# One phase for layer A's projection and prompt attention in place of two

## The chip, the cores and the metric

The kernel runs on one core of one Trainium2 chip. The core has five engines with instruction streams of their own: TensorE (PE in the profile; PEld is its loading of weights), VectorE (DVE), ScalarE (ACT), GpSimd (POOL) and SyncE (SP), which here only issues transfers. Sixteen DMA engines move data. Semaphores are the only order between the engines: an instruction that waits holds up everything behind it on its own engine. The metric is the device time of one execution in microseconds (us), taken as the median of several; lower is better.

## The reference, cut to what matters

One inference step of a two-layer encoder over 1024 new prompt frames and 8 x 16 frames of running streams, all float32, model width 1024. The change touches the first half of layer A:

```python
hn  = rmsnorm(h, norm_attn[0])                       # h is the input x, 1152 rows of 1024
qkv = hn @ w_qkv_a[0]                                # 1024 -> 3072
q, k, v = jnp.split(qkv, [A_QK, 2 * A_QK], axis=-1)  # 16 heads of 64 for q and k, 8 of 128 for v
q, k = rope(q, pos), rope(k, pos)
# prompt rows: two softmax maps m = 0, 1 of each of the 8 heads, mask by chunks of 64 frames
s = einsum('bqhmd,bkhmd->bhmqk', q, k) * 64 ** -0.5
p = softmax(where(mask, s, NEG))
o = einsum('bhqk,bkhe->bqhe', p[:, :, 0] - lam * p[:, :, 1], v)
```

The rotated k and v are outputs too. The 128 sample rows go through the same projection, and their attention over a cache of 1024 keys a stream is a phase of its own (decode attention).

## The kernel before, in words

The program is a row of phases with a barrier between them. Rows are handled as 9 tiles of 128 (`RT`; tiles 0 to 7 prompt, tile 8 sample). Float32 products are made of three matmuls over a high and a low part of each operand (`product`: high x high, high x low, low x high).

Phase `qkv` (`dense_phase`) comes first. The input rows, held for the whole program in `h_rows`, are normed and transposed into `a_xt_hi` and `a_xt_lo`; the weights come in six pieces of 512 columns, ACT makes their high parts, POOL their low parts. For every piece and row tile PE runs 24 matmuls of 512 columns (8 slices of the depth, three products each), 1296 in all. DVE rotates q and k; q goes to a scratch in memory, k and v to the outputs.

Phase `pa` (`prompt_attention`) reads q, k and v back for one head (a pair of maps) after the other, with both halves duplicated (`pa_k_dup`, `pa_q_dup`), and transposes them. Its unit is a step: one query tile t (0 to 7) of one head, with t + 1 key tiles. PE makes the scores of the next step's two maps, then the values product of the step before, then transposes the weights of this step; DVE takes the maximum of a map's row and, when both exponentials are in, combines the two maps; ACT makes the two exponentials and copies transposed weights out of PSUM (`pa_wT`). So the copies of one step are read by PE a step later.

Phase `da` (`decode_attention`) streams the two caches, 128 transfers of 512 KB. It starts behind the barrier, when the rows of attention output are in `o_scratch`. Later phases are not touched, but they use `h_rows` as the residual.

The order on each engine is the order in which the code of its block issues. Three lines of the changed kernel set the order that the prediction speaks of, PE's, ACT's and DVE's turn of slot i:

```python
# PE:   project(i), scores(i - 2, 0), scores(i - 2, 1), qk_columns(i - 1), weights(i - 3), values(i - 3)
# ACT:  exp(i - 2, 0), v_rows(i - 1), qk_high(i - 1), exp(i - 2, 1), weights_out(i - 3), weight_high
# DVE:  rope(i - 1), outputs(i - 4), maximum(i - 2, 0), maximum(i - 2, 1), qk_low(i - 1), combine(i - 2)
```

Of the kernel before, what the change touches and what calls it, by code (L numbers as in the profile page):

```python
# [13 lines left out]
P = 128  # L14
# [67 lines left out]
class Core:  # L82


    def __init__(self, nc, ctx, hsel, x_prompt, x_sample):
        self.nc, self.hsel, self.sems = nc, hsel, []
        self.x = x_prompt, x_sample
        self.s_row = [nc.alloc_semaphore(name=f"row{r}") for r in range(RT)]
        self.sems += self.s_row
        self.h = ctx.enter_context(nc.sbuf_tensor("h_rows", [P, RT, D], F32))  # L90
        self.const = ctx.enter_context(nc.sbuf_tensor("const_sb", [P, NCONST], F32))
        self.ident = self.const[:, C_IDENT:C_IDENT + P]
        self.neglam = ctx.enter_context(nc.sbuf_tensor("neglam", [P, 1], F32))
        self.lamcol = ctx.enter_context(nc.sbuf_tensor("lamcol", [P, 1], F32))

    def load_row(self, sp, r):

        sp.dma_start(self.h[:, r, :], rows_of(*self.x, r)).then_inc(self.s_row[r], 16)

# [39 lines left out]

FIRST_ROWS = 3


def start_phase(nc, core, table, lams):

    with ExitStack() as ctx:
# [8 lines left out]
        @block.sync  # L156
        def _(sp):
            for i, v in enumerate(lams):
                sp.dma_start(lv[:, i, :], v.rearrange("a d -> (a d)").partition_broadcast(P)).then_inc(s_load, 16)
            sp.dma_start(core.const[:], table).then_inc(s_load, 16)  # L160
            for r in range(FIRST_ROWS):
                core.load_row(sp, r)

# [30 lines left out]
class Norm:  # L194
# [9 lines left out]
    def __init__(self, core, sb, ps, sem, tag, kind, gain, src=None, buffers=2):  # L204
# [13 lines left out]
        self.s_x = [sem(f"{tag}x{x}") for x in range(2)]  # L218
        self.steps, self.first = 0, False

# [28 lines left out]
    def scalar(self, act, r):  # L249

        if self.first:
            act.wait_ge(self.core.s_row[r], 16)
        if self.own_rows:
            self.buffer_free(act, r)
            act.activation(self.buffer(r), self.core.h[:, r, :], ACT.Square,  # L255
                           accum_out=self.stat[:, r, 0:1]).then_inc(self.s_sq, 1)
        elif self.kind == "head":
            act.wait_ge(self.s_x[r % 2], 16 * (r // 2 + 1))
            if r:
                act.wait_ge(self.s_pre, r)  # L260
            act.activation(self.sqh[:], self.buffer(r), ACT.Square).then_inc(self.s_sq, 1)
        if self.kind != "plain":
            act.wait_ge(self.s_pre, r + 1)
            act.activation(self.rstd[:, r, 0:self.w], self.rstd[:, r, 0:self.w], ACT.Sqrt).then_inc(self.s_root, 1)  # L264
        if r:
            self.high(act, r - 1)
            self.load(act, r + 1)
# [84 lines left out]
def dense_phase(nc, core, tag, kind, gain, src, pieces, forget=None, following=None, swap=None):  # L352
# [8 lines left out]
    with ExitStack() as ctx:  # L361
        sb, ps, sem = scope(core, ctx, tag)
        norm = Norm(core, sb, ps, sem, "", kind, gain, src) if kind else None
        if kind == "rms":
            norm.first = True
        nxt = None
# [48 lines left out]
        def _(sp):  # L415
# [11 lines left out]
            load(1)  # L427
            if kind == "rms":
                core.load_row(sp, FIRST_ROWS)
                core.load_row(sp, FIRST_ROWS + 1)  # L430
            if forget:
# [4 lines left out]
            for n in range(2, PARTS * len(pieces)):  # L436
                load(n)
                if kind == "rms" and n + FIRST_ROWS < RT:
                    core.load_row(sp, n + FIRST_ROWS)

# [195 lines left out]
def mlp_phase(nc, core, tag, w_up, w_down, following, y_rows=None):  # L636
# [5 lines left out]
    with ExitStack() as ctx:  # L642
# [109 lines left out]
        def _(dve):  # L752
# [26 lines left out]
            nxt.vector(dve, RT - 1)  # L779
            nxt.low(dve, RT - 1)  # L780


# [433 lines left out]

def decode_attention(nc, core, tag, fox, q_rows, k_new, v_new, k_cache, v_cache, logf_new, logf_cache, cum, o_rows):

# [3 lines left out]
    with ExitStack() as ctx:  # L1222
# [20 lines left out]
                             "sel", "st"))  # L1243
        s_kd, s_vd = [sem(f"kd{x}") for x in range(KR)], [sem(f"vd{x}") for x in range(VR)]
        s_ke, s_se, s_pe = ([sem(f"{n}{x}") for x in range(2)] for n in ("ke", "se", "pe"))
        if fox:
# [18 lines left out]
        def _(sp):  # L1265
# [37 lines left out]
            for t in range(CT):  # L1303
                load_v(NB - 1, t)
            sp.wait_ge(s_st, 16 * NB + 16)

        @block.gpsimd
# [211 lines left out]
        def _(act):  # L1519
# [18 lines left out]

            act.dma_start(vn[:], v_new).then_inc(s_st, 16)
            for x in range(2):  # L1540
                for g in range(2):
# [76 lines left out]
def stream_step(nc, a, o):  # L1618
# [20 lines left out]
    with ExitStack() as ctx:  # L1639
# [3 lines left out]
        wa = a["w_qkv_a"].rearrange("n d e -> (n d) e")  # L1643
        with ExitStack() as rows:
            core.normed_rows(rows, "a")
            dense_phase(nc, core, "qkv", "rms", a["norm_attn"][0, :], None,
                        [(wa, c, "rope", (*qd, c)) for c in (0, HALF)]
                        + [(wa, D + c, "rope", (kv["ak_p"], kv["ak_s"], c)) for c in (0, HALF)]
                        + [(wa, 2 * D + c, "store", (kv["av_p"], kv["av_s"], c)) for c in (0, HALF)])
        prompt_attention(nc, core, "pa", False, q, kv["ak_p"], kv["av_p"], None, None, ao)  # L1650
        decode_attention(nc, core, "da", False, q[SEQ:ROWS, :], kv["ak_s"], kv["av_s"], cak, cav, None, None, None, ao)
        with ExitStack() as rows:
# [53 lines left out]
```

## Time and profile before

| what | us |
|---|---|
| median of 3 timed runs (lowest, highest) | 3875.71 (3875.17, 3880.41) |
| span of the profiled execution, first to last instruction | 3875.0 |
| PE busy in it | 3483.5 (90%) |
| DVE busy | 1676.6 (43%) |
| ACT busy | 1099.1 (28%) |
| POOL busy | 478.8 (12%) |

The profiled execution's own time is its span and less than a microsecond around it. Busy shares are over all phases; a matmul is pipelined, so its listed duration (about 0.4 us for 512 columns) is longer than the distance from one start to the next, and it is that distance that a run of matmuls costs. What a phase is worth is read from the windows of that phase.

### The profile page before, as it was taken

To read this page: it belongs to the slowest core of one execution; us is meant where nothing else is said; L and a number is where in the kernel's file an instruction comes from. 1 tells how busy PE (TensorE), PEld (TensorE's weight loads), DVE (VectorE), ACT (ScalarE), POOL (GpSimd) and SP (SyncE) were. 2 spreads that over 40 slices of the span, in tenths; PEclk is the share of its full clock that TensorE was granted. 3 is DMA by queue.
4 is the path that set the end of the run, shared out by engine and by line. 5 is a ranking of instruction groups with operands and counts; after the bars stand their busy time and mean duration, and the time that the engine had idled before them with its cause. 6 is when DMAs were issued, how large, how long until landed. Compare 5 with 4: busy or idle time off the path is not lost. (4 is left out here: it accounts for less than half of the span.)

```text
span 3875.0 us, 59511 instructions
## 1 busy us (share of the span) xinstructions
PE 3483.5 (90%) x22994; PEld 2992.9 (77%) x22994; DVE 1676.6 (43%) x2828; ACT 1099.1 (28%) x2118; POOL 478.8 (12%) x188
## 2 busy tenths in 40 slices
PE   6998887886799999999799978877978799999998
PEld 5886776765699999999588767765656799999997
DVE  4432886545444444444212156643432344444445
ACT  3001664433211111222202046642332221121112
POOL 2110000002011111111211000000001111111110
PEclk9998998998899999999799989988998899999999
DMA  4223443972111111110212143427762111111111
GB/s 141 90 81 85 93 92 112 337 289 89 60 38 38 43 43 43 43 43 11 72 61 90 52 95 77 84 61 231 276 229 71 49 43 43 43 43 43 43 43 49
DMA packets 284887, 345.93 MB, mean 89 GB/s; under 512 B 155136, under 2 KB 204448, under 8 KB 284768
## 3 DMA queue, kind: packets, MB, share of 16 engines
q1 hardware_dynamic: 262352, 296.18, 24.7%
q10 hardware_dynamic: 20128, 39.93, 2.9%
q0 software_dynamic: 2304, 8.39, 0.7%
q8 instruction: 72, 1.18, 0.1%
q14 instruction: 31, 0.25, 0.0%
HBM read 300.46 MB, written 43.98 MB: 89 GB/s over the span
## 5 line engine op out<-in xcount | busy, mean ns | idle before, releaser
L772 DVE TENSOR_TENSOR h_rows<-h_rows,m_dn 128x512 f32<-128x512 f32 x576 | 391.4, 686 | 325.4 <-PE m_dn L346 325.4
L344 PE MATMUL m_dn<-m_dn_hi,m_hid_hi 128*128 128x512 f32 x1152 | 449.4, 390 | 0.0
L345 PE MATMUL m_dn<-m_dn_lo,m_hid_hi 128*128 128x512 f32 x1152 | 448.4, 389 | 0.0
L346 PE MATMUL m_dn<-m_dn_hi,m_hid_lo 128*128 128x512 f32 x1152 | 448.2, 389 | 0.0
L756 DVE TENSOR_TENSOR m_relu<-m_relu 128x384 f32<-128x384 f32 x192 | 157.3, 819 | 515.2 <-ACT m_relu L737 515.2
L344 PE MATMUL m_up<-b_xt_hi,m_up_hi 128*128 128x384 f32 x768 | 261.7, 341 | 17.1 <-POOL m_up_lo L677 17.1
L344 PE MATMUL m_up<-c_xt_hi,m_up_hi 128*128 128x384 f32 x768 | 262.0, 341 | 15.1 <-POOL m_up_lo L677 15.1
L677 POOL TENSOR_TENSOR m_up_lo<-m_up_raw,m_up_hi 128x2048 fp32r<-128x2048 f32 x32 | 147.6, 4614 | 931.4 <-ACT m_up_hi L727 931.4
L346 PE MATMUL m_up<-c_xt_hi,m_up_lo 128*128 128x384 f32 x768 | 259.6, 338 | 0.0
L345 PE MATMUL m_up<-c_xt_lo,m_up_hi 128*128 128x384 f32 x768 | 259.6, 338 | 0.0
L345 PE MATMUL m_up<-b_xt_lo,m_up_hi 128*128 128x384 f32 x768 | 259.4, 338 | 0.0
L346 PE MATMUL m_up<-b_xt_hi,m_up_lo 128*128 128x384 f32 x768 | 259.3, 338 | 0.0
L346 PEld LDWEIGHTS m_dn<-m_dn_hi,m_hid_lo 128*128 128x128 f32 x1152 | 216.3, 188 | 45.4
L344 PEld LDWEIGHTS m_dn<-m_dn_hi,m_hid_hi 128*128 128x128 f32 x1152 | 216.3, 188 | 44.7 <-DVE h_rows L772 1.2
L345 PEld LDWEIGHTS m_dn<-m_dn_lo,m_hid_hi 128*128 128x128 f32 x1152 | 216.3, 188 | 43.4
L732 ACT ACTIVATE m_dn_hi<-m_dn_raw 128x2048 fp32r<-128x2048 f32 x32 | 61.3, 1916 | 632.8 <-PE m_dn L346 631.5
L737 ACT ACTIVATE m_relu<-m_up 128x384 f32<-128x384 f32 x192 | 94.5, 492 | 446.9 <-PE m_up L346 446.9
L679 POOL TENSOR_TENSOR m_dn_lo<-m_dn_raw,m_dn_hi 128x2048 fp32r<-128x2048 f32 x32 | 147.6, 4612 | 550.3 <-ACT m_dn_hi L732 550.3
L344 PE MATMUL kv_acc<-kv_w_hi,b_xt_hi 128*128 128x512 f32 x432 | 177.3, 410 | 6.4 <-POOL kv_w_lo L451 6.4
L345 PE MATMUL kv_acc<-kv_w_lo,b_xt_hi 128*128 128x512 f32 x432 | 175.7, 407 | 0.0
L346 PE MATMUL kv_acc<-kv_w_hi,b_xt_lo 128*128 128x512 f32 x432 | 175.5, 406 | 0.0
L344 PE MATMUL qkv_acc<-qkv_w_hi,a_xt_hi 128*128 128x512 f32 x432 | 171.8, 398 | 0.0
(328 smaller groups left out, 6943.2 us busy)
## 6 DMA issues: line engine op xcount, KB each, us to landing
da_k_tiles<-in_cache_a_k SPq DMA_DIRECT2D x64, 512.0 KB, 5.8
da_v_tiles<-in_cache_a_v SPq DMA_DIRECT2D x64, 512.0 KB, 5.2
m_up_raw<-in_w_up SPq DMA_DIRECT2D x32, 1024.0 KB, 5.3
m_dn_raw<-in_w_down SPq DMA_DIRECT2D x32, 1024.0 KB, 4.8
db_k_tiles<-in_cache_b_k SPq DMA_DIRECT2D x64, 512.0 KB, 4.9
db_v_tiles<-in_cache_b_v SPq DMA_DIRECT2D x64, 512.0 KB, 4.9
qkv_w_raw<-in_w_qkv_a SPq DMA_DIRECT2D x24, 512.0 KB, 4.0
pa_k_dup<-out_ak_p SPq DMA_DIRECT2D x32, 256.0 KB, 4.4
```

Source lines behind the costliest of these rows:

```text
L344: pe.matmul(out, lh, rh, start=start, stop=False)
L345: pe.matmul(out, lh, rl, start=False, stop=False)
L346: return pe.matmul(out, ll, rh, start=False, stop=stop)
L677: pool.tensor_tensor(up_lo[:], up_raw[:], up_hi[:].bitcast(F32), ALU.subtract).then_inc(s_ul, 1)
L679: pool.tensor_tensor(dn_lo[:], dn_raw[:], dn_hi[:].bitcast(F32), ALU.subtract).then_inc(s_dl, 1)
L732: act.activation(dn_hi[:], dn_raw[:], ACT.Copy).then_inc(s_dh, 1)
L737: act.activation(rl[:, n % 2, :], ups[n % 3][:, 0:GW], ACT.Relu).then_inc(s_ue, 1)
L756: dve.tensor_tensor(sq[:, n % 2, :], rl[:, n % 2, :], rl[:, n % 2, :], ALU.mult).then_inc(s_sq, 1)
L772: dve.tensor_tensor(hc, hc, dns[n % 3][:], ALU.add).then_inc(s_de, 1)
```

## The change

Phases `qkv` and `pa` are replaced by one phase `fa` (`fused_attention`). It goes through 8 heads x 9 row tiles = 72 slots. In slot i it projects row tile r = i mod 9 for head p = i div 9 alone: 384 columns (128 each of q, k and v), 24 matmuls in one run, 1728 over all slots. Then comes a block of attention matmuls for slots already projected: scores of slot i - 2, transposes of q and k of slot i - 1, transposes of the weights and the values product of slot i - 3. Three more turns drain the end.

The norm is folded in: raw rows are transposed, the gain goes into the weights (a POOL multiplication), the row's scale into the rotation and into the copy of v. The input rows are loaded into a buffer whose space is used again, so `h_rows` is loaded once more at the start of decode attention, by nine transfers on ACT's queue. q and k are no longer read back; k, v and the attention output are stored slot by slot, from SP. q^T, k^T, transposed weights, and the values product share two PSUM banks (`fa_t`) in a fixed turn.

```diff
+def fused_attention(nc, core, tag, x_rows, gain, w, k_out, v_out, q_sample, o_rows):
...
+            def bank_free(pe, u):
+                if u >= 2:
+                    pe.wait_ge(s_tf[u % 2], u // 2)
...
+            def project(i, k0):
+                (p, r), acc = place(i), A[i % 2][:, 0:SEG]
+                if k0 == 0:
...
+                    if i >= 2:
+                        pe.wait_ge(s_v, i - 1)
+                for k in range(k0, k0 + 2):
...
+                    ins = product(pe, acc, x, (whi[:, n % 3, kk, :], wlo[:, n % 3, kk, :]), k == 0, k == KT - 1)
...
+            for i in range(SLOTS + 3):
+                now = i < SLOTS
+                if now:
+                    for k0 in range(0, KT, 2):
+                        project(i, k0)
+                scores(i - 2, 0)
+                scores(i - 2, 1)
+                qk_columns(i - 1)
+                if i + 2 < RT:
+                    x_columns(i + 2)
+                weights(i - 3)
+                values(i - 3)
...
+            def weights_out(j):
...
+                for x, (k0, cnt) in enumerate(groups(j % RT)):
+                    u = units["w", j, x]
+                    act.wait_ge(s_t, u + 1)
+                    if s and x == 0:
+                        act.wait_ge(s_t, last_o[s - 1] + 1)
+                    act.activation(wT[:, k0 * P:(k0 + cnt) * P], T[u % 2][:, 0:cnt * P],
+                                   ACT.Copy).then_inc(s_tf[u % 2], 1)
...
+            for i in range(SLOTS + 3):
+                p, r = place(i)
+                exp(i - 2, 0)
+                v_rows(i - 1)
+                qk_high(i - 1)
...
+                exp(i - 2, 1)
+                weights_out(i - 3)
...
+            if residual:
+                for r in range(RT):
+                    act.dma_start(core.h[:, r, :], rows_of(*residual, r)).then_inc(s_h, 16)
...
-        prompt_attention(nc, core, "pa", False, q, kv["ak_p"], kv["av_p"], None, None, ao)
-        decode_attention(nc, core, "da", False, q[SEQ:ROWS, :], kv["ak_s"], kv["av_s"], cak, cav, None, None, None, ao)
+        fused_attention(nc, core, "fa", (xp, xs), a["norm_attn"][0, :], wa, (kv["ak_p"], kv["ak_s"]),
+                        (kv["av_p"], kv["av_s"]), qd[1], ao)
+        core.residual_rows(ctx)
+        decode_attention(nc, core, "da", False, q[SEQ:ROWS, :], kv["ak_s"], kv["av_s"], cak, cav, None, None, None, ao,
+                         residual=(xp, xs))
```

On PE before, one step of prompt attention between its scores and the next ones (the q/k transposes `pa_kq`, the values product `pa_o` of the step before, the weight transposes `pa_t` of this one) stands so:

```order
L979 MATMUL pa_s<-pa_mask_r,pa_ident_r 128x128
L953 REGISTER_ALU
L955 MATMUL pa_kq<-const_sb,pa_k_dup 128x128 [waits pa_ke]
L955 MATMUL pa_kq<-const_sb,pa_k_dup 128x128 x3
L1003 REGISTER_ALU [waits pa_oe]
L1006 REGISTER_ALU [waits pa_vd0]
L1014 MATMUL pa_o<-pa_v_rows,pa_wT 128x128 [waits pa_te1,pa_te0]
L1014 MATMUL pa_o<-pa_v_rows,pa_wT 128x128 x7
L988 REGISTER_ALU
L993 MATMUL pa_t<-const_sb,pa_probs 128x128 [waits pa_te0,pa_w]
L993 MATMUL pa_t<-const_sb,pa_probs 128x128 x3
```

On PE of the changed kernel, the end of the block in the last slot of head 0 (scores of tile 6, q/k of tile 7, weights and values of tile 5) stands so:

```order
L963 MATMUL fa_s<-fa_mask_r,fa_ident_r 128x128
L974 MATMUL fa_t<-const_sb,fa_qk_rows 128x128 [waits fa_tfree0,fa_ov]
L974 MATMUL fa_t<-const_sb,fa_qk_rows 128x128 x3
L987 MATMUL fa_t<-const_sb,fa_probs 128x128 [waits fa_tfree1,fa_w]
L987 MATMUL fa_t<-const_sb,fa_probs 128x128 x3
L987 MATMUL fa_t<-const_sb,fa_probs 128x128 [waits fa_tfree0]
L987 MATMUL fa_t<-const_sb,fa_probs 128x128
L1002 MATMUL fa_t<-fa_v_rows,fa_wT 128x128 [waits fa_tfree1,fa_v,fa_tfree0]
L1002 MATMUL fa_t<-fa_v_rows,fa_wT 128x128 x5
L332 MATMUL fa_acc<-fa_w_hi,fa_xT_hi 128x384 [waits fa_wlo,fa_v]
L333 MATMUL fa_acc<-fa_w_lo,fa_xT_hi 128x384
```

The values product has moved behind the weight transposes of its own tile, right ahead of the next run of projections; it waits for both banks (`fa_tfree`) to be copied out.

On ACT before, one step of prompt attention (exponentials of the next step's two maps, then the copies of this step's weights) stands so:

```order
L1090 ACTIVATE pa_probs,pa_row_sum<-pa_s,pa_neg_max 128x896 [waits pa_nm]
L1057 ISA
L1061 ACTIVATE pa_kT_hi<-pa_kq 128x512 [waits pa_kt]
L1089 REGISTER_ALU
L1090 ACTIVATE pa_probs,pa_row_sum<-pa_s,pa_neg_max 128x896 [waits pa_nm]
L1082 ISA
L1094 ACTIVATE pa_wT<-pa_t 128x512 [waits pa_t]
L1082 REGISTER_ALU
L1094 ACTIVATE pa_wT<-pa_t 128x512 [waits pa_t]
```

On ACT of the changed kernel, the turn of a slot with scores of tile 6 stands so:

```order
L1065 ACTIVATE fa_probs,fa_row_sum<-fa_s,fa_neg_max 128x896 [waits fa_nm]
L1056 ACTIVATE fa_v_rows<-fa_acc,fa_rstd 128x128 [waits fa_rope]
L1075 ACTIVATE fa_kT_hi<-fa_t 128x2x128 [waits fa_t]
L1076 ACTIVATE fa_qT<-fa_t 128x256
L1065 ACTIVATE fa_probs,fa_row_sum<-fa_s,fa_neg_max 128x896 [waits fa_nm]
L1087 ACTIVATE fa_wT<-fa_t 128x512 [waits fa_t]
L1087 ACTIVATE fa_wT<-fa_t 128x256 [waits fa_t]
```

The place of the copies is the same, behind both exponentials of another tile; three small instructions have come in between the exponentials.

## Rows read from the trace of the kernel before

**Rows 1.** Windows of projection, prompt attention and decode attention: us, busy (instructions), clock, DMA.

```profile
core 0: us, PE busy (x) PEld busy (x) DVE busy (x) ACT busy (x) POOL busy (x), PEclk, DMA share, GB/s
10.80:354.50 343.70, 314.39 (x1368) 252.43 (x1368) 125.55 (x207) 46.84 (x70) 58.67 (x26) 1.00 0.27 90
354.50:646.50 292.00, 238.81 (x1632) 210.92 (x1632) 226.91 (x448) 176.57 (x417) 7.24 (x8) 0.93 0.41 87
646.50:876.70 230.20, 191.52 (x3136) 150.18 (x3136) 103.68 (x192) 89.18 (x180) 4.94 (x17) 0.95 0.83 301
```

**Rows 2.** A window inside the projection, its columns as above.

```profile
100.00:150.00 50.00, 50.00 (x216) 40.24 (x215) 20.38 (x36) 4.13 (x4) 9.74 (x4) 1.00 0.27 90
```

**Rows 3.** Timeline of prompt attention: start, us, engine, line, what; idle before and its releaser.

```profile
478.12 1.11 ACT L1090 ACTIVATE pa_probs<-pa_s,pa_neg_max 128x1024 f32<-128x1024 f32 x1 [0.70 <-DVE pa_neg_max L1151]
...
478.40 0.22 PE L979 MATMUL pa_s<-pa_mask_r,pa_ident_r 128*128 128x128 f32 x1
478.66 1.09 DVE L1151 TENSOR_REDUCE pa_neg_max<-pa_s 128x1 f32<-128x896 f32 x1 [0.32 <-PE pa_s L979]
...
479.22 0.27 ACT L1094 ACTIVATE pa_wT<-pa_t 128x128 f32<-128x128 f32 x1
...
479.79 1.01 ACT L1090 ACTIVATE pa_probs<-pa_s,pa_neg_max 128x896 f32<-128x896 f32 x1 [0.29 <-DVE pa_neg_max L1151]
...
627.99 0.86 ACT L1094 ACTIVATE pa_wT<-pa_t 128x512 f32<-128x512 f32 x2
628.73 0.70 ACT L1090 ACTIVATE pa_probs<-pa_s,pa_neg_max 128x512 f32<-128x512 f32 x1
```

**Rows 4.** Timeline of PE in the MLP, 24 matmuls of 384 columns in one run.

```profile
1119.85 0.34 PE L344 MATMUL m_up<-b_xt_hi,m_up_hi 128*128 128x384 f32 x1
...
1123.89 0.34 PE L346 MATMUL m_up<-b_xt_hi,m_up_lo 128*128 128x384 f32 x1
```

**Rows 5.** Timeline of PE in prompt attention: 8 transposes, 14 values matmuls.

```profile
380.33 1.09 PE L993 MATMUL pa_t<-const_sb,pa_probs 128*128 128x128 f32 x8 [0.74 <-DVE pa_probs L1166]
...
624.77 1.78 PE L1014 MATMUL pa_o<-pa_v_rows,pa_wT 128*128 128x128 f32 x14
```

**Rows 6.** Groups of prompt attention by line and shape: busy us, mean ns | idle before.

```profile
L1094 ACT ACTIVATE pa_wT<-pa_t 128x512 f32<-128x512 f32 x48 | 27.4, 590 | 0.0
L1151 DVE TENSOR_REDUCE pa_neg_max<-pa_s 128x1 f32<-128x1024 f32 x16 | 19.6, 1222 | 10.6 <-PE pa_s L979 10.6
L1151 DVE TENSOR_REDUCE pa_neg_max<-pa_s 128x1 f32<-128x512 f32 x16 | 11.0, 688 | 1.5 <-PE pa_s L979 0.5
L1090 ACT ACTIVATE pa_probs<-pa_s,pa_neg_max 128x512 f32<-128x512 f32 x16 | 11.0, 688 | 5.8 <-DVE pa_neg_max L1151 5.5
L1166 DVE SCALAR_TENSOR_TENSOR pa_probs<-pa_probs,pa_factor 128x896 f32<-128x896 f32 x8 | 9.2, 1152 | 0.3
L1094 ACT ACTIVATE pa_wT<-pa_t 128x256 f32<-128x256 f32 x16 | 6.1, 380 | 0.8 <-PE pa_t L993 0.8
L1166 DVE SCALAR_TENSOR_TENSOR pa_probs<-pa_probs,pa_factor 128x256 f32<-128x256 f32 x8 | 3.9, 484 | 0.3
```

**Rows 7.** A group of the projection's rotation, columns as above.

```profile
L551 DVE TENSOR_TENSOR qkv_out_rows<-qkv_times_cos,qkv_times_sin 128x256 f32<-128x256 f32 x36 | 21.9, 608 | 1.3
```

**Rows 8.** Start of the projection: a window, and rows of the timeline.

```profile
0.00:50.00 50.00, 17.70 (x81) 14.59 (x82) 12.72 (x28) 19.09 (x29) 19.88 (x12) 1.00 0.68 229
...
18.22 2.35 POOL L451 TENSOR_TENSOR qkv_w_lo<-qkv_w_raw,qkv_w_hi 128x1024 fp32r<-128x1024 f32 x1 [17.64 <-ACT qkv_w_hi L576]
19.45 1.04 ACT L255 ACTIVATE qkv_xn<-h_rows 128x1024 f32<-128x1024 f32 x1
35.62 0.78 PE L344 MATMUL qkv_acc<-qkv_w_hi,a_xt_hi 128*128 128x512 f32 x1
```

**Rows 9.** Timeline of PE in prompt attention around a long wait, and windows.

```profile
441.20 0.33 PE L993 MATMUL pa_t<-const_sb,pa_probs 128*128 128x128 f32 x1 [0.55 <-DVE pa_probs L1166]
443.83 0.76 PE L1014 MATMUL pa_o<-pa_v_rows,pa_wT 128*128 128x128 f32 x2 [2.30 <-ACT pa_wT L1094]
...
443.00:448.00 5.00, 4.17 (x16) 3.63 (x16) 1.93 (x5) 1.21 (x4) 0.89 (x1) 0.66 0.48 140
612.00:614.00 2.00, 1.31 (x8) 0.84 (x7) 1.93 (x6) 1.21 (x2) 0.00 (x0) 1.00 0.00 0
```

**Rows 10.** Decode attention: a window near its start, and the cache transfers' issue row.

```profile
655.00:660.00 5.00, 4.31 (x20) 3.32 (x18) 0.00 (x0) 2.89 (x5) 0.57 (x2) 0.50 0.46 187
...
da_k_tiles<-in_cache_a_k SPq DMA_DIRECT2D x64, 512.0 KB, 5.8
```

More of the change, by code:

```diff
@@ L87, in __init__ @@
         self.x = x_prompt, x_sample
-        self.s_row = [nc.alloc_semaphore(name=f"row{r}") for r in range(RT)]
-        self.sems += self.s_row
-        self.h = ctx.enter_context(nc.sbuf_tensor("h_rows", [P, RT, D], F32))
         self.const = ctx.enter_context(nc.sbuf_tensor("const_sb", [P, NCONST], F32))
@@ L94, in __init__, with residual_rows @@
         self.lamcol = ctx.enter_context(nc.sbuf_tensor("lamcol", [P, 1], F32))
-    def load_row(self, sp, r):
-        sp.dma_start(self.h[:, r, :], rows_of(*self.x, r)).then_inc(self.s_row[r], 16)
+    def residual_rows(self, ctx):
+        self.h = ctx.enter_context(self.nc.sbuf_tensor("h_rows", [P, RT, D], F32))
     def normed_rows(self, ctx, tag):
@@ L136, in scope @@
     return sb, ps, sem
-FIRST_ROWS = 3
 def start_phase(nc, core, table, lams):
@@ L160, in _ @@
             sp.dma_start(core.const[:], table).then_inc(s_load, 16)
-            for r in range(FIRST_ROWS):
-                core.load_row(sp, r)
         @block.scalar
@@ L218, in __init__ @@
         self.s_x = [sem(f"{tag}x{x}") for x in range(2)]
-        self.steps, self.first = 0, False
+        self.steps = 0
     def sync(self, sp):
@@ L249, in scalar @@
     def scalar(self, act, r):
-        if self.first:
-            act.wait_ge(self.core.s_row[r], 16)
         if self.own_rows:
@@ L363, in dense_phase @@
         norm = Norm(core, sb, ps, sem, "", kind, gain, src) if kind else None
-        if kind == "rms":
-            norm.first = True
         nxt = None
@@ L427, in _ @@
             load(1)
-            if kind == "rms":
-                core.load_row(sp, FIRST_ROWS)
-                core.load_row(sp, FIRST_ROWS + 1)
             if forget:
@@ L437, in _ @@
                 load(n)
-                if kind == "rms" and n + FIRST_ROWS < RT:
-                    core.load_row(sp, n + FIRST_ROWS)
         @block.gpsimd
@@ L1211, in _, with decode_attention @@
             run(Turn(TURNS - 1, last=True))
-def decode_attention(nc, core, tag, fox, q_rows, k_new, v_new, k_cache, v_cache, logf_new, logf_cache, cum, o_rows):
+def decode_attention(nc, core, tag, fox, q_rows, k_new, v_new, k_cache, v_cache, logf_new, logf_cache, cum, o_rows,
+                     residual=None):
     with ExitStack() as ctx:
@@ L1244, in decode_attention @@
         s_kd, s_vd = [sem(f"kd{x}") for x in range(KR)], [sem(f"vd{x}") for x in range(VR)]
+        s_h = sem("residual")
         s_ke, s_se, s_pe = ([sem(f"{n}{x}") for x in range(2)] for n in ("ke", "se", "pe"))
@@ L1305, in _ @@
             sp.wait_ge(s_st, 16 * NB + 16)
+            if residual:
+                sp.wait_ge(s_h, 16 * RT)
         @block.gpsimd
@@ L1539, in _ @@
             act.dma_start(vn[:], v_new).then_inc(s_st, 16)
+            if residual:
+                for r in range(RT):
+                    act.dma_start(core.h[:, r, :], rows_of(*residual, r)).then_inc(s_h, 16)
             for x in range(2):
@@ L1643, in stream_step @@
         wa = a["w_qkv_a"].rearrange("n d e -> (n d) e")
[L1644 to L1649, printed above, removed]
-        prompt_attention(nc, core, "pa", False, q, kv["ak_p"], kv["av_p"], None, None, ao)
-        decode_attention(nc, core, "da", False, q[SEQ:ROWS, :], kv["ak_s"], kv["av_s"], cak, cav, None, None, None, ao)
+        fused_attention(nc, core, "fa", (xp, xs), a["norm_attn"][0, :], wa, (kv["ak_p"], kv["ak_s"]),
[3 more added lines that the diff above has]
+                         residual=(xp, xs))
         with ExitStack() as rows:
```

378 lines of the change are left out of this document (added).

## The prediction

> **What bounds the kernel now.** I read the windows of the three phases first [rows 1], because the busy shares of the whole execution mix stages with different limits. In the projection PE has 314 of 344 us; the rest is the wait for first data. A window inside it [rows 2] shows PE busy all the time, 216 matmuls in 50.0 us, 0.2315 us each: a run bound by PE. In prompt attention PE has 239 of 292 us, DVE 227, ACT 177, and the clock falls to 0.93: no engine is full, so the phase is set partly by PE and partly by a chain. The timeline shows the chain's links [rows 3]: the last score matmul starts at 478.40, DVE's maximum starts at 478.66 and takes 1.09, the exponential starts 0.04 later and takes 1.01. PE covers most of this because it is a step ahead with scores and a step behind with values. Decode attention has the DMA engines busy for 0.83 of the time: its transfers bound it.
>
> **The projection.** The 1296 matmuls of 512 columns cost 1296 x 0.2315 = 300 us. They become 1728 of 384. The nearest row is the MLP's run of 384 columns: 23 steps from 1119.85 to 1123.89, 0.176 us each [rows 4], so 1728 x 0.1757 = 304 us, 4.2 a slot. The smaller tile costs 4 us; I take 4.32 a slot, 0.1 for starting after a wait. What the projection brings is therefore only what it hides of attention's waits. A run of projection hides work that is ready when it starts: the rotation, the maximum and combination of earlier slots. But the new scores come behind the run, and the weight copies that values needs stand behind both new exponentials on ACT. Values stands right ahead of the next run. So in every slot the whole chain scores, maximum, exponential, exponential, copies, values lies in the open on PE, and what could cover it, the next run, is queued behind.
>
> **One slot, worked out.** Take the slot with scores of tile 6 (896 columns, weights of tile 5). After the run of 4.32: one map's scores are two matmuls of 512, two of 384 and the mask, 2 x 0.2315 + 2 x 0.176 + 0.11 = 0.93 (128 columns at 0.11, from 8 transposes in 1.09, whose last is 0.33 itself [rows 5]). Then 0.15 until the maximum starts, 1.09 for it, 0.04, 1.01 for the exponential [rows 3]; its accumulator read adds nothing, since 478.12 to 479.22 is the exponential's own 1.10. Between the exponentials stand three copies: 0.27, 0.38 and 0.38 by the groups and the timeline [rows 3, 6], 1.03 together; but a pair of copies listed at 0.59 and 0.38 lets the next instruction start after 0.74 (627.99 to 628.73), 0.12 less for each, which makes 0.7. I take 0.8. The second exponential is 1.01; its maximum is done by then (1.09 after the first, while ACT had 1.81 of work). The weight copies of six tiles take 0.86, as in that pair, and PE starts 0.04 behind. Values is 6 x 0.127 = 0.76 (14 in 1.78 [rows 5]). Sum: 4.32 + 0.93 + 0.15 + 1.09 + 0.04 + 1.01 + 0.8 + 1.01 + 0.90 + 0.76 = 11.0 us. PE's own work in it is 4.3 + 1.9 + 0.4 + 0.7 + 0.8 = 8.1, and 3 us are waits.
>
> Tile 3 in the same way, with 0.69 for maximum and exponential [rows 6]: 4.32 + 0.58 + 0.15 + 0.69 + 0.04 + 0.69 + 0.8 + 0.69 + 0.53 (one copy, between 0.38 and 0.59) + 0.38 = 8.9. Between these two the slot grows by 0.72 a tile, so tiles 1 to 6 take 7.4, 8.1, 8.9, 9.6, 10.4 and 11.1, together 55.5. Tile 7's scores fall into the next head's slot 0, behind the sample tile, which has no q and k to copy: 11.1. Slot 1 has no scores, but weights and values of tile 7, whose second group waits until both readers have emptied the bank of q/k: 8.7. Slot 2 has tile 0 alone: 5.7. **One head: 81.0 us**; seven heads 567.
>
> **What lies beside it.** DVE in the slot of tile 6: the rotation, four instructions of 256 or 128 columns, about 2.1 (the 256-column one is 0.61 [rows 7]), two maxima 2.2, low parts 0.8, combination 1.6 (1.15 of it the 896-column product [rows 6]), outputs 0.35: 7 of 11 us, and all but the maxima beside the chain. If rotation or combination came late, PE would wait at the q/k or weight transposes for the excess; there are 4 us to spare. POOL makes gains and low parts 16 times for 128 x 384, some 15 us a head out of 81, hidden. SP's stores per slot hold nothing up, as each buffer is used again three slots later.
>
> **Start and end.** Before, PE's first projection came at 35.62, behind 229 GB/s of loads, POOL's low parts (2.35 us for 1024 columns) and ACT's squares (1.04) [rows 8]. After, 2.5 MB of x and weights come first, 11 us at that rate, then eight POOL operations of some 0.95 (2.35 x 384/1024 with the fixed part): slot 0 lasts about 23.7 us from the phase's start. Slot 1 waits for the remaining rows, 3.7 MB and 16 us at that rate, and the squares: 16. The other seven slots of head 0 take 61.2 and 1.7 each for transposes of x (8 x 0.11 and bank waits): 73. Head 0: 113. The three drain turns and the last store: 15. **Total at full clock 113 + 567 + 15 = 695 us**, against 344 + 292 = 636.
>
> **The clock.** The trace of before holds one fall that resembles the new block: between 441.2 and 443.83 PE had one transpose, and the window from 443 to 448 shows a granted clock of 0.66 [rows 9], that is 3.4 of 5 us at 1.2 GHz instead of 2.4, 1.6 to 1.7 us lost. After a shorter wait the window 612 to 614 kept 1.00. In the new slots of tiles 4 to 7 PE has about 1 us of transposes in the 3.3 to 4.2 us between the end of scores and values; these resemble the first case. I take 4 falls in each of 8 heads, 32 x 1.6 = 51 us. The bounds are 0 and 64 falls, 102 us.
>
> The Trainium skill, "TensorE: Matmul & The Clock Gate", section "Loop structure matters more than you think", says that matmuls kept back to back stay at the fast clock, and that a loop nest with a long wait before each group lets it fall. By that rule this kernel has both, dense runs and a wait ahead of each: for every block it gives 4046, for the runs alone 3944; the row at 441.2 speaks for the rule, that at 612 says that a wait may be short enough.
>
> **Decode attention.** The nine reloads of the input are 4.7 MB at its start, on ACT's queue. At the phase's 301 GB/s [rows 1] they would take 16 us from the cache transfers, at worst; at best nothing, for the window from 655 to 660 shows the DMA engines busy for 0.46 only, and the cache has 64 transfers of 512 KB for keys alone, which are fetched ahead [rows 10]. I take 9, between.
>
> The Trainium skill, "DMA: Bandwidth & Descriptors", section "Issuing engines are not separate DMA queues", says that transfers from different engines run on the same 16 DMA engines and interleave; by it the reload costs its full 16, and the sum would be 4002. No row here has two such streams apart.
>
> **Sum.** The new phase ends at 10.8 + 695 + 51 = 757, against 646.5: +110.5. With decode's +9 it is +119.5. The profiled span of 3875.0 is within 0.7 of the median of 3875.71, so 3875.7 + 119.5 = **3995 us**, 3.1% slower.
>
> **The rivals.**
> (A) As worked out; with chain terms wrong by 0.3 us in 56 slots (17) and the number of falls between 14 and 50 (29 either way) its own range is 3965 to 4040. Chance 0.55.
> (B) The clock holds, because the transposes in the block suffice as at 612: 3995 - 51 = 3944, range 3925 to 3965. For it: falls before were rare, and a run of 4.2 us stands in each slot. Chance 0.20.
> (C) It falls in nearly every block: 3995 + 51 = 4046, with the copies at their full 1.03 and the reload at 16 up to 4075. For it: every block but tile 0's holds a wait. Chance 0.16.
> (D) The other side: PE never waits long, because values' copies come before the second exponential's end matters. PE's own work per head is 38.0 projection, 10.6 scores, 3.5 and 4.0 transposes, 4.5 values: 60.5. Eight heads are 484, with 31 more at the start and 15 at the end 531, against 636; with the reload's 9 that is -95, 3780. It would take the copies ahead of the exponentials on ACT; the order shows them behind both. Chance 0.06. The point from which it decides: of the 8 x 20.5 = 164 us of waits and 51 of clock, 120 must go before the sign turns.
> (E) In between, half of these covered, within 0.2% of before, which is about what a measurement of this kernel can tell from no change. Chance 0.03.
>
> The range 3930 to 4070 leaves out D, E and the ends of B and C. Slower A, B, C: 0.91; same 0.03; faster 0.06.
>
> **What would show it.** Right: 24 matmuls of projection in 4.2 us without a break; PE's largest waits at values, ended by ACT's weight copies, and ahead of these ACT waiting for DVE's maxima; a slot of tile 6 near 11 us, tile 3 near 9, a head near 81 at full clock and near 87 as granted; clock below 0.95 over the phase, with falls behind the waits of late tiles; the phase's end near 757; decode 5 to 16 us longer, with idle PE at its start. Wrong: a head near 61 to 65 us (D), a granted clock of 1.00 (B), waits at q/k transposes ended by the rotation (DVE as the bound, which adds to the slot), or a slot 0 later than 35 us.

## The result, and the profile after

The changed kernel takes 4048.18 us (median of 4 runs, 4041.16 to 4053.66) against 3875.44 before: a ratio of 1.0436, 95% interval [1.0407, 1.0466]. It is slower by 4.4%, where 3.1% were forecast. Its profiled execution, the fastest of the four, has a span of 4039.5 us.

The windows of the new phase, of six of its heads from slot (1,0) to (7,0), and of decode attention (us, busy time and instructions of PE, PEld, DVE, ACT, POOL, clock, DMA share, GB/s), beside [rows 1]:

```profile
10.80:802.20 791.40, 613.22 (x3432) 578.04 (x3432) 395.35 (x822) 243.26 (x656) 150.72 (x129) 0.90 0.14 41
132.17:696.87 564.70, 452.25 (x2523) 429.51 (x2522) 289.05 (x600) 164.35 (x462) 113.43 (x96) 0.90 0.13 35
802.00:826.00 24.00, 12.27 (x116) 9.58 (x120) 3.97 (x6) 6.03 (x11) 0.89 (x3) 0.74 0.96 378
```

The start of decode attention in the kernel before, for the last of these lines:

```profile
646.00:670.00 24.00, 15.54 (x150) 11.93 (x151) 6.00 (x10) 6.70 (x13) 0.89 (x3) 0.66 0.72 254
```

The phase ends at 802.2, where the two old phases ended at 646.5: 155.7 of the 164.5 us that the span grew. A head takes 564.7 / 6 = 94.1 us. PE is busy for 452 of 565 us, and at a clock of 0.90. Decode attention runs from 802.2 to 1038.1, 235.9 us against 230.2. The 3 us that are left lie in later phases, which the change does not touch.

What PE waits for, by the groups of PE from 130 to 725 us (busy us, mean ns | idle before, what ended it):

```profile
L332 PE MATMUL fa_acc<-fa_w_hi,fa_xT_hi 128*128 128x384 f32 x456 | 176.4, 387 | 2.0 <-ACT fa_v_rows L1056 2.0
L1002 PE MATMUL fa_t<-fa_v_rows,fa_wT 128*128 128x128 f32 x474 | 85.4, 342 | 81.7 <-ACT fa_wT L1087 76.5 <-issue 5.1
L987 PE MATMUL fa_t<-const_sb,fa_probs 128*128 128x128 f32 x231 | 37.6, 277 | 34.2 <-DVE fa_qT L1182 34.2
```

Nearly all idle time stands before values (81.7 us), as forecast, and before the second group of weight transposes (34.2 us), which the prediction had in slot 1 alone. The projection itself waits for 2.0 us in all. (The transposed weights fill one bank of PSUM for up to four key tiles and two banks for more; the "second group" is what goes into the second. DVE's "low part" is its step that makes the low parts of transposed q and k; the bank they lay in is free after it.) One slot on the timeline, with scores of tile 6 (start, us, engine, line; idle before and its releaser), to be read beside [rows 3]; the run of 24 matmuls began at 310.43:

```profile
314.68 0.40 PE L960 MATMUL fa_s<-fa_kT_hi,fa_qT 128*128 128x512 f32 x1
315.76 2.09 DVE L1168 TENSOR_REDUCE fa_neg_max<-fa_s 128x1 f32<-128x896 f32 x2 [3.71 <-PE fa_s L963]
316.89 1.01 ACT L1065 ACTIVATE fa_probs<-fa_s,fa_neg_max 128x896 f32<-128x896 f32 x1 [7.67 <-DVE fa_neg_max L1168]
317.89 0.36 ACT L1056 ACTIVATE fa_v_rows<-fa_acc,fa_rstd 128x128 f32<-128x128 f32 x1
318.14 0.38 ACT L1075 ACTIVATE fa_kT_hi<-fa_t 128x256 fp32r<-128x256 f32 x1
318.40 0.39 ACT L1076 ACTIVATE fa_qT<-fa_t 128x256 fp32r<-128x256 f32 x1
318.66 1.03 ACT L1065 ACTIVATE fa_probs<-fa_s,fa_neg_max 128x896 f32<-128x896 f32 x1
319.26 0.43 DVE L1182 SCALAR_TENSOR_TENSOR fa_qT<-fa_t,fa_qT 64x256 fp32r<-64x256 f32 x1
319.64 0.96 ACT L1087 ACTIVATE fa_wT<-fa_t 128x512 f32<-128x512 f32 x2
319.74 0.44 PE L987 MATMUL fa_t<-const_sb,fa_probs 128*128 128x128 f32 x2 [2.21 <-DVE fa_qT L1182]
320.70 1.58 PE L1002 MATMUL fa_t<-fa_v_rows,fa_wT 128*128 128x128 f32 x12 [0.52 <-ACT fa_wT L1087]
```

The next run starts at 322.03: the slot took 11.60 us, with 2.73 of waits, against 11.0 and 3 forecast. Values for six key tiles is twelve records and 1.33 us; the prediction had 0.76 for it. And the second weight transposes did not start before DVE had emptied the bank of q and k (319.26 + 0.43 = 319.69), a link that the prediction did not have in this slot.

The clock, beside [rows 9]; PE's timeline after slot 3's wait in head 1, and a window in it:

```profile
171.25 0.46 PE L1002 MATMUL fa_t<-fa_v_rows,fa_wT 128*128 128x128 f32 x2 [1.95 <-ACT fa_wT L1087]
171.47 0.42 PE L332 MATMUL fa_acc<-fa_w_hi,fa_xT_hi 128*128 128x384 f32 x1
171.73 0.42 PE L333 MATMUL fa_acc<-fa_w_lo,fa_xT_hi 128*128 128x384 f32 x1
171.94 0.52 PE L334 MATMUL fa_acc<-fa_w_hi,fa_xT_lo 128*128 128x384 f32 x1
172.26 0.52 PE L332 MATMUL fa_acc<-fa_w_hi,fa_xT_hi 128*128 128x384 f32 x1
...
175.37 0.34 PE L333 MATMUL fa_acc<-fa_w_lo,fa_xT_hi 128*128 128x384 f32 x1
175.55 0.34 PE L334 MATMUL fa_acc<-fa_w_hi,fa_xT_lo 128*128 128x384 f32 x1
...
172.00:175.00 3.00, 3.00 (x11) 3.00 (x10) 2.55 (x6) 0.00 (x0) 0.37 (x1) 0.50 0.01 3
```

The matmuls lengthen from 0.42 to 0.52 us and then follow each other at 0.32 us and not 0.176, with a granted clock of 0.50 in the window: half speed, 1.2 GHz. After 175 us they are at full speed again; "a projection at half speed" below means a run that was slow for a part like this one. This run took 5.8 us and not 4.26. I added up, over the 70 slots from (0,2) on, what a run took beyond 4.26 and what values took beyond 0.222 for each key tile: 45 and 20 us, **65 us** for the clock. What is left of a slot is called its clean time below (medians over heads 1 to 7), and their sum over nine slots a clean head: 84.95 us.

The 65 us are of one execution. The profile of e7 below, whose phase has the same code, ends the phase at 816.5 and not at 802.2; the same sums give the same clean head of 84.95 there, and 77 us for the clock, with 42 slow projections of 70 in place of 35.

### The profile page after: what moved, and what is told of

Its sections match the earlier page's. It is cut to its first block and busy times, and to the rows that moved or that the text cites. A ratio compares the mean times of both kernels' runs of the same rounds, so it can differ in the third digit from the quotient of the medians.

```text
span 4039.5 us, 60654 instructions
## 1 busy us (share of the span) xinstructions
PE 3547.9 (88%) x23426; PEld 3111.1 (77%) x23426; DVE 1721.6 (43%) x2995; ACT 1118.7 (28%) x2287; POOL 565.0 (14%) x284
## 5 line engine op out<-in xcount | busy, mean ns | idle before, releaser
L332 PE MATMUL fa_acc<-fa_w_hi,fa_xT_hi 128*128 128x384 f32 x576 | 222.5, 386 | 9.7 <-POOL fa_w_lo L912 7.3
L1065 ACT ACTIVATE fa_probs<-fa_s,fa_neg_max 128x256 f32<-128x256 f32 (+7 forms) x128 | 95.7, 748 | 450.8 <-DVE fa_neg_max L1168 450.8
L333 PE MATMUL fa_acc<-fa_w_lo,fa_xT_hi 128*128 128x384 f32 x576 | 212.9, 370 | 0.0
L334 PE MATMUL fa_acc<-fa_w_hi,fa_xT_lo 128*128 128x384 f32 x576 | 210.9, 366 | 0.0
```

What stands on the lines that cost most here:

```text
L332: pe.matmul(out, lh, rh, start=start, stop=False)
L333: pe.matmul(out, lh, rl, start=False, stop=False)
L334: return pe.matmul(out, ll, rh, start=False, stop=stop)
L1065: act.activation(pr[:, s % 2, m, 0:n], S[m][:].rearrange("p a b -> p (a b)")[:, 0:n], ACT.Exp, bias=nmx[:, col:col + 1], accum_out=dsum[:, ...
```

## The experiments

Times are medians of 4 runs; a ratio is to the kernel before in the same job. Theory 1 is the prediction's: scores to values lies open behind the run, and the clock falls in it. The rival is that the fused form itself is dear (384 columns, shared banks, DVE's fuller turn).

**e1: the run cut into four parts.**

```diff
-                if now:
-                    for k0 in range(0, KT, 2):
-                        project(i, k0)
+                parts = [lambda k0=k0: project(i, k0) if now else None for k0 in range(0, KT, 2)]
+                parts[0]()
                 scores(i - 2, 0)
+                parts[1]()
                 scores(i - 2, 1)
                 qk_columns(i - 1)
...
+                parts[2]()
                 weights(i - 3)
+                parts[3]()
                 values(i - 3)
```

> Only the order of PE's code is changed: the run of 24 projection matmuls is cut into four parts of 6 (1.05 us each) and these stand between the scores, the transposes and the values product. Theory 1 (what costs is that the chain from scores over DVE's maxima and ACT's exponentials and copies to values lies open on PE behind the run, and the clock that falls in it): PE then has work in every gap. Its own work is 60.5 us a head by the prediction, 64.5 with values at the 0.22 us for each key tile that the changed kernel's trace shows, so 8 heads are 516, with the 46 of start and end the phase ends at 573, with leftover waits between 575 and 610 in place of 802, and the time is 3815 to 3855 us: faster than the kernel before. Rival 2 (the fused form itself costs: 384-column matmuls, two shared banks, DVE with rotation, maxima and combination in one turn): over 3950. The granted clock of the phase should be over 0.97 by theory 1.

Measured: 3829.93 us, ratio 0.9875 [0.9847, 0.9903]; the phase ends at 591.6. Window of the inner heads:

```profile
130.00:550.00 420.00, 412.12 (x2657) 393.61 (x2656) 303.55 (x638) 176.59 (x488) 108.81 (x91) 1.00 0.17 47
```

Its groups with the waits, as listed above for the changed kernel:

```profile
L1002 PE MATMUL fa_t<-fa_v_rows,fa_wT 128*128 128x128 f32 x439 | 58.7, 278 | 5.0 <-ACT fa_wT L1089 4.8
L987 PE MATMUL fa_t<-const_sb,fa_probs 128*128 128x128 f32 x219 | 35.9, 277 | 2.8 <-DVE fa_qT L1184 2.1
```

PE is busy for 412 of 420 us at full clock, and its waits there are 4.8 us for weight copies and 2.1 for the low part. The same work on the same engines is 210 us shorter by PE's order alone, and faster than the kernel before. The rival falls.

**e2: the run unbroken, scores ahead of it.**

```diff
+                scores(i - 2, 0)
+                scores(i - 2, 1)
                 if now:
                     for k0 in range(0, KT, 2):
                         project(i, k0)
-                scores(i - 2, 0)
-                scores(i - 2, 1)
...
                 exp(i - 2, 0)
+                exp(i - 2, 1)
                 v_rows(i - 1)
...
-                exp(i - 2, 1)
                 weights_out(i - 3)
```

> The run of 24 matmuls stays unbroken; the scores are put ahead of it, and ACT makes both exponentials during the run, before the copies of v and of q, k. Theory 1: maxima and exponentials are covered by the run, and only the copies of q/k and weights lie open. From rows: the slot with scores of tile 6 goes from 11.6 to 1.81 + 4.25 + 2.9 + 1.33 = 10.3, of tile 3 from 9.1 to 7.7, of tile 7 from 11.8 to 9.4: some 10.5 us a head, 84 in all, and about half of the 65 us that the clock costs: 3900 to 3965 us, still slower than the kernel before. Rival (an unbroken run in itself is what costs, wherever the scores stand): within 15 us of 4048.

Measured: 3948.0 us, 1.0192 [1.0149, 1.0235], as theory 1 said. The phase ends at 708.0, its clock is 0.98. So an unbroken run is not what most of the loss comes from: 100 of the 173 us go when the maxima and exponentials lie beside it. The other 73 stay, with the copies still in the open.

**e3: one part of four moved into the block.**

```diff
-                    for k0 in range(0, KT, 2):
+                    for k0 in range(0, KT - 2, 2):
                         project(i, k0)
...
+                if now:
+                    project(i, KT - 2)
                 weights(i - 3)
```

> One of the four parts of the projection (6 matmuls, 1.05 us) is put between the transposes of q/k and those of the weights; three parts stay in one run ahead of the scores. Theory 1: each wait of PE for weight copies (1.95 to 3.0 us) shrinks by the 1.05 us that now lie in it, in 8 slots of 9: 8.4 us a head, 67 in all, and as the waits are then shorter the clock falls less, some 40 of 65 us: 3915 to 3985 us. Rival (waits do not shrink because the copies come later by as much, as the accumulator is done later): within 15 us of 4048.

Measured: 3918.28 us, 1.0098 [1.0068, 1.0128]. The waits behind it shrank by just the part's 1.05 us: in slot 8 from 2.21 to 1.17, in slot 7 from 2.08 to 1.02, in slot 3 from 1.95 to 0.90. The gain of 130 us is more than the 67 of the waits; the granted clock is 0.99 from 140 to 590 us.

**e4: weight copies ahead of the second exponential on ACT.**

```diff
-                exp(i - 2, 1)
                 weights_out(i - 3)
+                exp(i - 2, 1)
```

> Only ACT's order is changed: the weight copies stand ahead of the second exponential. Theory 1, with the rows of the changed kernel's trace: in the slots whose weights fill one bank (scores of tiles 1 to 4) values no longer waits for an exponential of 0.48, 0.59, 0.70 and 0.80, together 2.6 us a head; in the slot of tile 7 it saves 1.1; in those of tiles 5 and 6 the second group of weights waits for DVE's low part of q and k anyway, and 0.2 each is saved. Together 4.1 a head, 32 us, with some of the clock 32 to 45: 4003 to 4016 us. Rival A (the second exponential counts in every slot): 47 us and more, under 4000. Rival B (ACT is not what values waits for): no change.

Measured: 4015.85 us, 1.0357 [1.0326, 1.0389]. The total is at the upper end of what was expected, the slots are not as expected. The wait in the slot of tile 7 went from 3.00 to 1.91, as said, but those of tiles 1 to 4 went from 1.95, 1.99, 2.09 and 2.20 to 1.96, 1.99, 1.99 and 1.89. A clean head is 83.44, so 1.5 us a head came from the chain and not 4.1, and 11 us from the clock (65 to 54). These 23 us are most of the 24.9 by which the two profiled executions differ; the medians differ by 32. The changed kernel's timeline tells why, in a slot of tile 1:

```profile
542.25 0.30 ACT L1087 ACTIVATE fa_wT<-fa_t 128x128 f32<-128x128 f32 x1
542.40 0.43 DVE L1182 SCALAR_TENSOR_TENSOR fa_qT<-fa_t,fa_qT 64x256 fp32r<-64x256 f32 x1
542.93 0.46 PE L1002 MATMUL fa_t<-fa_v_rows,fa_wT 128*128 128x128 f32 x2 [1.95 <-ACT fa_wT L1087]
```

Values is put down to ACT's copy, but that was done at 542.55; DVE's low part ended at 542.83 and PE started 0.1 behind it. With one group of weights, values needs the bank that held q and k. The path is first exponential, copies of v, q and k, low part, bank; the second exponential is beside it, but for 0.1 and 0.3 us in the slots of tiles 3 and 4.

**e5: the copy of v ahead of the first exponential.**

```diff
-                exp(i - 2, 0)
                 v_rows(i - 1)
+                exp(i - 2, 0)
```

> Only ACT's order is changed: the copy of v stands ahead of the first exponential (its input is there during the run) and not between the exponentials. It is the control for the next run, which needs it. Theory 1: 0.25 us (its start to the next start, 317.89 to 318.14 in the changed kernel's trace) leave the chain of 7 slots a head: 14 us, with some of the clock up to 25: 4023 to 4034 us. Rival (ACT's turn is not in the chain): no change.

Measured: 3984.88 us, 1.0275 [1.0255, 1.0296]: a gain of 63, and 14 to 25 were expected. The chain gave 2.4 us in a clean head (82.58), 19 in all: some 0.25 in each of the seven slots, as expected, and 0.58 in slot 2, where the projection behind had waited for this copy. The price of the clock fell from 65 to 30 us. The 19 and the 35 make 54, and the phase of the profiled execution is 52.3 shorter (749.9 against 802.2); the rest of the 63 is the difference between medians and profiled executions. Slot 3's wait is now 1.70, and the projection behind it was at half speed in none of heads 1 to 7, where it had been in six.

**e6: the waits filled with matmuls that nobody reads**, on top of e5.

```diff
+            def busy(i, count):
+                pe.wait_ge(s_v, i)
+                for x in range(count):
+                    pe.matmul(A[(i + 1) % 2][:, SEG:HALF], core.ident, core.const[:, C_BLK:C_BLK + P], start=True, stop=True)
...
+                    if x and j + 3 < SLOTS and j % RT != 6:
+                        busy(j + 3, 7 if step(j + 1) is not None else 4)
...
+                if step(i - 3) is not None and now:
+                    t = (i - 3) % RT
+                    busy(i, 11 if t == 6 else 7 if t < 4 else 2 if t == 7 else 1)
                 values(i - 3)
```

> On top of the run before, PE makes extra matmuls that nothing reads (identity by mask, 128 columns, two records and 0.22 us each as in the values product) in the waits for weight copies: 7 in waits of 1.7 to 1.95 us, 11 in that of 2.75, 4 and 1 to 2 in the smaller ones. No wait ends earlier by them; the only thing they can change for the better is the clock. Theory 1: runs and values products behind the waits lose their slow matmuls, whose price in the changed kernel's trace is 45 us in the runs over 4.26 and 20 us in the values products over 0.22 a key tile, 65 together: 3965 to 3985 us, with a granted clock near 1.00 in the phase. Rival A (the slow matmuls cost nothing, since PE would wait for something else): within 10 us of the run before. Rival B (extra matmuls come in the way of the real ones): slower than it.

Measured: 3963.43 us, 1.0223 [1.0206, 1.024], just under the expected range. Windows of the inner heads of e5, then of e6:

```profile
132.50:700.00 567.50, 456.92 (x2790) 433.41 (x2788) 318.76 (x665) 187.38 (x511) 118.72 (x100) 0.96 0.14 37
```

```profile
132.00:690.00 558.00, 537.89 (x3662) 517.10 (x3662) 322.12 (x677) 188.05 (x513) 114.95 (x97) 1.00 0.14 38
```

The extra work brings the clock to 1.00 and makes the phase 24 us shorter (725.7 against 749.9); e5 had 30 us of clock to lose. Each head from 1 to 6 now takes 82.6 to 82.7 us as executed, which is the clean head that was worked out from e5: so the clean times are real, and the extra matmuls are in the way of nothing there. What was not won back lies in part in the three drain turns, where no wait is filled and the clock falls (the last 12 us of e6's phase):

```profile
713.60:725.70 12.10, 8.79 (x38) 8.15 (x38) 1.62 (x3) 1.20 (x2) 0.01 (x1) 0.60 0.04 11
```

From the changed kernel, 65 for the clock and 19 for the chain make 84. The medians differ by 84.8, but that they agree so well is partly chance, as the 65 are of the fastest execution: the profiled phases differ by 76.5.

**e7, e8: the input loaded again behind the last cache transfer**, on the changed kernel and on e1.

```diff
+            if residual:
+                for r in range(RT):
+                    sp.dma_start(core.h[:, r, :], rows_of(*residual, r)).then_inc(s_h, 16)
             sp.wait_ge(s_st, 16 * NB + 16)
...
-            if residual:
-                for r in range(RT):
-                    act.dma_start(core.h[:, r, :], rows_of(*residual, r)).then_inc(s_h, 16)
```

> The nine transfers that load the input again are issued from SP behind the last cache transfer and not from ACT at the start of decode attention. Prediction's term: decode attention is 9 us longer because of them; the changed kernel's trace shows 235.9 (802.2 to 1038.1) against 230.2 (646.5 to 876.7). Theory 1: they take DMA time from the cache at the start, and decode goes back to within 2 us of 230.2; 4040 to 4046 us. Rival A (hidden wherever they stand): decode stays near 236. Rival B (at the end they are waited for by the barrier): decode longer than 236.

> Both edits that paid by theory 1: the run cut into four parts as in e1, and the reload behind the cache. Expected 3830 less 2 to 9 for the reload: 3821 to 3828 us, faster than both kernels. Rival (the reload is hidden either way): 3830 within 3.

Measured: 4044.54 us, 1.0433 [1.0415, 1.045], and 3829.06 us, 0.988 [0.9863, 0.9896]: neither can be told from its base. So e8 came out as its rival said, and e7's total lies in the expected range for no reason of the reload: decode took 234.1 and 236.2 us, neither back near 230.2 nor clearly longer than before. In e7 the barrier came 6.4 us after the last store's issue (1044.2 to 1050.6), where it took 2.3 before (874.4 to 876.7): what the start got back, the end seems to have waited for.

**e9: no reload; e10: the reload between the last batch's value loads**, both on e1. Both take out ACT's transfers at the start; the rest of e10's edit:

```diff
             for t in range(CT):
                 load_v(NB - 1, t)
+                if residual and t < 3:
+                    for r in range(3 * t, 3 * t + 3):
+                        sp.dma_start(core.h[:, r, :], rows_of(*residual, r)).then_inc(s_h, 16)
```

> The run cut into four parts as in e1, and the reload of the input left out: POOL sets the buffer to zero instead, so the residual is missing from everything behind. No transfer is left of the nine. If they are what makes decode attention 236 to 238 us long in all kernels so far, it takes 230 to 231 us here, and the time is 5 to 7 us under e1's: 3823 to 3825. Rival (something else of the new phase lengthens decode, as what it leaves in flight): decode stays at 235 or over.

> On e1, the nine transfers are issued from SP, three each behind the first three loads of the last batch's values. In the stretch of 15 us from 20 to 35 us before decode's end the DMA engines are busy for 0.34 to 0.40 only, so 4.7 MB find some 9 us of room there. If the transfers cost because they lie where the DMA engines are full (the start) or where the barrier waits for them (the end), decode takes 231 to 233 us here and the time is 3825 to 3827. Rival (they push back the value loads behind them on the same queue and cost as much): decode 236.

Measured: 3825.85 us, 0.9863 [0.9847, 0.9879], and 3824.76 us, 0.9862 [0.9846, 0.9879]. The totals overlap with e1's; decode's length has to decide, 228.6 and 231.3 us against e1's 235.4. The eight profiles with the reload at the start have decode at 233.4 to 238.5 us, so both are shorter than any of them, but each is a single reading. The stretch of 796 to 811 us of e8 and of e10:

```profile
796.00:811.00 15.00, 9.01 (x107) 6.07 (x105) 2.45 (x5) 4.36 (x7) 0.00 (x0) 0.77 0.34 102
```

```profile
796.00:811.00 15.00, 8.72 (x94) 5.86 (x90) 2.68 (x7) 4.67 (x9) 0.00 (x0) 0.77 1.01 394
```

The DMA engines have 0.34 of this stretch busy without the transfers and all of it with them, and PE does as much in it. By e9's decode, the reload costs 6.8 us at the start in e1 and 2.7 here, with an uncertainty of 2 to 3 us by that spread. e10 has the lowest median, 1.4% under the kernel before, but cannot be told from e1.

**e11: both exponentials last on ACT, the run unbroken.**

```diff
-                exp(i - 2, 0)
                 v_rows(i - 1)
                 qk_high(i - 1)
...
-                exp(i - 2, 1)
                 weights_out(i - 3)
+                exp(i - 2, 0)
+                exp(i - 2, 1)
```

> On the changed kernel with its unbroken run: ACT's turn is copy of v, copies of q/k, copies of weights, and only then both exponentials, whose results PE needs in the next slot alone. Theory 1 as corrected by e4 (in the slots of tiles 1 to 6 values waits for the shared bank of q/k, which DVE's low part empties behind ACT's copies of q/k, not for the second exponential): the first exponential leaves that path, but the low part still follows the maxima on DVE, so PE's waits behind the weight transposes fall from 1.7 to 2.0 us (with v first, e5) to some 1.2, ended by DVE's low part, and from 2.75 to some 0.5 in the slot of tile 7: some 6 us a head, 50 in all, and 20 to 28 of the 30 that the clock still cost in e5: 3985 - 75 = 3910, range 3890 to 3930 us, still slower than the kernel before. Rival (the prediction's chain, exponentials and weight copies, is all that values waits for): the waits fall to 0.5 us in every slot, another 0.7 us in 7 slots of 8 heads, under 3880 us.

Measured: 3952.6 us, 1.0194 [1.017, 1.0218], outside the expected range. The waits are near those of the corrected theory: 1.59, 1.48, 1.37 and 1.26 in slots 3 to 6, 1.21 in slots 7 and 8 ahead of the second weights, 0.79 in that of tile 7. The rival's 0.5 in every slot is seen in none of these. A clean head is 77.86, 4.7 less than in e5, 38 us. But runs and values still take 31 us beyond their clean times, and I had expected 2 to 10. Values in slots 8 and 1 ran slowly in six of heads 1 to 7 each, and the projection of slot 0 took some 6.1 us in heads 2 to 7 and 6.7 in head 1. Not all of that is the clock, as two rows from head 2 show:

```profile
212.04 0.52 PE L334 MATMUL fa_acc<-fa_w_hi,fa_xT_lo 128*128 128x384 f32 x1
...
216.70 0.44 PE L332 MATMUL fa_acc<-fa_w_hi,fa_xT_hi 128*128 128x384 f32 x1 [0.36 <-POOL fa_w_lo L912]
```

The run begins at half speed, is back at full speed after some 2 us, and then waits for POOL's low parts of the new head's weights, for which PE did not wait in these heads of e5. These waits take 0.7 to 0.9 us in each of heads 2 to 7 and 2.4 in head 1, whose run was at full speed throughout. That is some 7 us together, so some 24 are the clock's. The other 7 are a price that the expectation did not have: POOL waits in turn for the high parts that ACT makes, and in head 2 ACT starts the last four of them at 211.1, as the run begins (211.26), where in the changed kernel it did so 1.5 us ahead (320.50 for the run at 322.03).

## Why the prediction was right, point by point

**The sign and the mechanism** were right: the run hides nothing of the block behind it (e1, e2, e3). The run is 4.25 us, where 4.32 was taken.

**The slot.** By slot 0 to 8 of a head the prediction had 11.1, 8.7, 5.7, 7.4, 8.1, 8.9, 9.6, 10.4, 11.1; the clean times are 11.79, 9.68, 5.84, 7.81, 8.38, 9.07, 9.96, 10.82, 11.60. The term that was mis-sized is values, "6 x 0.127": the fourteen records of [rows 5] are seven key tiles, two records each, so a key tile costs 0.22 and not 0.127. Over the 36 key tiles of a head that is 36 x 0.095 = 3.4 of the 4.0 us that a clean head took over 81.0, 27 us in all. As granted, a head took 94.1 us, where 87 was forecast.

**The link that ends last.** That the copies that values needs stand behind both new exponentials is true, but it decides the wait in the slot of tile 7 only, and by 0.1 and 0.3 us in those of tiles 3 and 4 (e4). In the others DVE's low part frees the bank (e4, e11). In the slot of tile 6 the two paths end within 0.1 us of each other, 319.69 and 319.64, and e4 took nothing off its waits, so the sum came out though the reason was another.

**The clock.** 32 falls at 1.6 were forecast, 51 us; it costs 65. 35 of 70 projections took over 4.56 us, so the count looks right, but the places are wrong and the count is luck: the prediction had all falls behind tiles 4 to 7, and in heads 1 to 7 there were 18 slow projections of 21 behind tiles 1 to 3, which had been left out, and 14 of 28 behind tiles 4 to 7. A slow projection cost 1.3 us on the average and 1.6 at most, the 1.6 of [rows 9]; the 20 us of slow values come on top. The Trainium skill, "TensorE: Matmul & The Clock Gate", section "Loop structure matters more than you think", lets PE go cold in a loop with a long DMA wait between its matmuls. The rows agree in kind, with waits for ACT and DVE in place of DMA: half of the projections were slow in the changed kernel, and in e1, with hardly any wait, the granted clock was 1.00.

**Decode** was forecast 9 longer; 5.7 were seen, 6.8 by e1 against e9. The Trainium skill, "DMA: Bandwidth & Descriptors", section "Issuing engines are not separate DMA queues", has transfers of several engines run on the same 16 DMA engines. The prediction took from it that the full 16 us would be lost. The start of decode had room that this left out: in its first 24 us the DMA engines were busy for 0.72 before and 0.96 after.

**The sum.** 8 x 4.0 for the clean heads and 14 for the clock are 46; the phase ended 45 later than forecast. Decode gave back 3, the later phases took 3, and the median lies 7 over the profiled execution. The time lies in the range, 53 over the forecast and above rival A's own range. It is near rival C's 4046, but not by C's way: half of the projections, not nearly all, were slowed, and over half of the 46 is values at 0.22 a key tile. The mechanism was right and the sum was short; the time is inside because the range reached 75 us above the forecast.

## What to carry to other kernels

A dense run hides only what is ready before it starts and is read after it ends. Where a chain crosses engines, cut the run and put its parts into the chain's gaps: the whole difference between 4.4% slower and 1.2% faster was PE's order. Count the records of an operation against the work they do before you price it, and look at every semaphore of a wait: the one that the profile names may have been done.

## What was not expected of the hardware

A small cut in a wait was worth more than itself: 0.25 us less in seven slots of a head (19 us by the clean heads, with what slot 2 gained) came with 35 us less lost to the clock, which is more than the 12 us by which two executions of the same code differ (65 and 77). Yet the wait alone does not tell where the clock falls: in e11 a projection that began at half speed stood behind slot 8, with waits of 1.21 and 0.52 us, in six of heads 1 to 7, and behind slot 3, with 1.59, in none. What decides is left open.
